# Log-sigmoid and key exit from PSUM on ScalarE, keys left unscaled, one square of x on VectorE, rank-16 rows multiplied from PSUM

## The diff under test

ScalarE reads the keys out of PSUM by a plain Copy, so they stay without the factor of the RMS norm; the factor's square is used instead where the attention scores of GLA (`rc2`) and the values of the state (`rb2`) are scaled. In the head loop min(z, 0) is made on ScalarE as Relu(-z - b), and VectorE takes it with its sign turned in the subtraction. VectorE squares and sums the third of five tiles of x. The rank rows are copied from PSUM as one, and multiplied by the spread factor read from PSUM instead of from `rb`. The spread factor's last 32 columns go to bank 4 instead of bank 0. Only renamings and the same replacement of `rc` by `rc2` are left out below.

```diff
@@ -197,7 +197,7 @@
         a1T = sb("a1T", [STACK, T])
-        rb = sb("rb", [P, T])
+        rb2 = sb("rb2", [P, T])
         vst, vst_part = twin("vst", "vst_part", [P, T])
@@ -279,6 +279,8 @@
         Dtot, Fsum, eS = sm[:, 170:174], sm[:, 174:176], sm[:, 176:177]
+        rc2 = sm[:, 182:187]
+        neg_b_a = sm[:, 187:191]
         ss2, r2, t2, r2half, r2sq = (sm[0:ROWS, a:a + 1] for a in range(177, 182))
...
@@ -461,7 +463,7 @@
                                x_cols(k, 0, TH, a), k == 0, k == KC - 1)
-                    if a == 1 and h == HEADS_B - 1 and k % 2:
+                    if a == 1 and h == HEADS_B - 1 and k % 2 and k < KC - 1:
                         mm.then_inc(unit_done, 1)
@@ -472,6 +474,8 @@
                                    start=True, stop=True)
+                    if a == 0 and h == HEADS_B - 2:
+                        mm.then_inc(unit_done, 1)
                 mm.then_inc(z_done, 1)
@@ -483,17 +487,19 @@
             pe.wait_ge(cst_in, 16)
             for j in range(NT):
                 n = NTOK[j]
-                mm = pe.matmul(ps[:, 2, j * P:j * P + n] if j < 4 else ps[:, 0, TH:TH + n],
+                if j == 4:
+                    pe.wait_ge(kb_ok, 1)
+                mm = pe.matmul(ps[:, 2, j * P:j * P + n] if j < 4 else ps[:, 4, TH:TH + n],
                                rc[0:n, j:j + 1].broadcast_to([n, P]), ident[0:n, 0:n], start=True, stop=True)
             mm.then_inc(rbc_done, 1)
             for h, bank in enumerate(KB_BANK):
                 if h == 1:
                     pe.wait_ge(rbc_ok, 1)
+                    pe.wait_ge(a1_ok, 3)
                 if h >= 2:
                     pe.wait_ge(kb_ok, h - 1)
                 mm = keys_b(h, 1, bank)
-                if h < HEADS_B - 1:
-                    mm.then_inc(kb_done, 1)
+                mm.then_inc(kb_done, 1)
                 if h == 1:
                     pe.wait_ge(wa2_ok, 2)
                     pe.wait_ge(a1s_ok, 1)
@@ -780,21 +786,33 @@
             high_parts(U_KB + 4)
             x_high(1)
 
-            for j in range(NT):
+            for j in (0, 1, 3, 4):
                 n = NTOK[j]
-                if j % 2 == 0:
+                if j in (0, 3, 4):
                     act.wait_ge(xk_in[j // 2], 16)
                 scratch = (big3, big2, big1)[j // 2][0:n, (j % 2) * D:(j % 2 + 1) * D]
                 ins = act.activation(scratch, xk_raw[0:n, j, :], ACT.Square, accum_out=ss[0:n, j:j + 1])
             link(ins)
+            act.wait_ge(sq_ok, 1)
             inverse_root(rc, ss, 1.0 / D, rraw_ok)
-            act.wait_ge(rbc_done, 1)
-            act.activation(rb[:, 0:512], ps[:, 2, :], ACT.Copy)
-            act.activation(rb[:, 512:T], ps[:, 0, TH:TH + T - 512], ACT.Copy).then_inc(rbc_ok, 1)
+            def keys_read(h, a, bank):
+                act.activation(kT[:, h, a * TH:(a + 1) * TH], ps[:, bank, 0:TH], ACT.Copy).then_inc(kb_ok, 1)
+
+            act.wait_ge(kb_done, HEADS_B)
+            for h in range(HEADS_B):
+                keys_read(h, 0, 4 + h)
+            act.wait_ge(nb_ok, 1)
+            act.wait_ge(a1_ok, 3)
+            act.activation(rb2[:, 0:512], ps[:, 2, :], ACT.Square)
+            act.activation(rb2[:, 512:T], ps[:, 4, TH:TH + T - 512], ACT.Square).then_inc(rbc_ok, 1)
             high_parts(U_QB + 2)
 
             for h in range(HEADS_B):
+                act.wait_ge(kb_done, HEADS_B + h + 1)
+                keys_read(h, 1, KB_BANK[h])
                 act.wait_ge(z_done, h + 1)
+                act.activation(halves(la[:, h, :]), ps[:, 0:2, 0:TH], ACT.Relu, scale=-1.0, bias=neg_b_a[:, h:h + 1])\
+                    .then_inc(z_min, 1)
                 link(act.activation(halves(th[:, 0, :]), ps[:, 0:2, 0:TH], ACT.Abs, bias=b_a(h)))
                 ins = act.activation(th[:, 0, :], th[:, 0, :], ACT.Exp, scale=-1.0)
                 ins.then_inc(z_abs, 1)
@@ -889,7 +907,7 @@
                 act.activation(by_h(att_hi[0:n, j, :])[:, :, 0:OWN], by_h(ps[0:n, 3 + j, 0:4 * OWN]), ACT.Copy,
-                               scale=rc[0:n, j:j + 1]).then_inc(atthi_ok, 1)
+                               scale=rc2[0:n, j:j + 1]).then_inc(atthi_ok, 1)
             act.activation(zeros_of(att_hi), ones[:, :].rearrange("p (j h n) -> p j h n", j=NT - 1, h=HEADS_B), ACT.Copy,
@@ -1044,8 +1062,13 @@
             dve.wait_ge(wa2_ok, 1)
             dve.tensor_tensor(wa2s[64:STACK, :], wa2[64:STACK, :], wa2s[64:STACK, :].bitcast(F32), ALU.subtract)\
                 .then_inc(wa2_ok, 1)
+            dve.wait_ge(xk_in[1], 16)
+            link(dve.tensor_tensor(big2[:, 0:D], xk_raw[:, 2, :], xk_raw[:, 2, :], ALU.mult))
+            dve.tensor_reduce(ss[:, 2:3], big2[:, 0:D], AX.X, ALU.add).then_inc(sq_ok, 1)
+            dve.tensor_scalar(neg_b_a, col[:, C_BA:C_BA + HEADS_B], -1.0, None, ALU.mult).then_inc(nb_ok, 1)
             dve.wait_ge(rraw_ok, 1)
             link(refine(ss, 1.0 / D, rc, t5))
+            dve.tensor_tensor(rc2, rc, rc, ALU.mult)
             dve.tensor_scalar(rq, r_own, DK ** -0.5, None, ALU.mult)
             dve.tensor_scalar(rhalf, r_own, 0.5, None, ALU.mult)
             dve.tensor_scalar(rquart, r_own, 0.25, None, ALU.mult).then_inc(r_ok, 1)
@@ -1070,25 +1093,16 @@
                 dve.tensor_scalar(kst[:, OWN:ROWS], G[:, 0, OWN:ROWS], -1.0, Fsum[:, 0:1], ALU.mult, ALU.add)
                 dve.tensor_scalar(kst[:, 0:OWN], G[:, 0, 0:OWN], -1.0, Fsum[:, 1:2], ALU.mult, ALU.add).then_inc(st_e, 1)
 
-            def rank_read(a):
-                c = slice(a * TH, (a + 1) * TH)
-                dve.tensor_tensor(a1T[:, c], ps[0:STACK, a, 0:TH], rb[0:STACK, c], ALU.mult).then_inc(a1_ok, 1)
-
-            def keys_read(h, a, bank):
-                c = slice(a * TH, (a + 1) * TH)
-                dve.tensor_tensor(kT[:, h, c], ps[:, bank, 0:TH], rb[:, c], ALU.mult).then_inc(kb_ok, 1)
-
-            dve.wait_ge(rbc_ok, 1)
             dve.wait_ge(unit_done, U_A1 + 1)
-            rank_read(0)
-            rank_read(1)
-            dve.wait_ge(a1_ok, 2)
+            dve.tensor_copy(halves(a1T[:, :]), ps[0:STACK, 0:2, 0:TH]).then_inc(a1_ok, 1)
+            dve.wait_ge(a1_ok, 1)
+            dve.wait_ge(rbc_done, 1)
+            for a, b, r in ((0, 4 * P, ps[0:STACK, 2, :]), (4 * P, T, ps[0:STACK, 4, TH:TH + T - 4 * P])):
+                dve.tensor_tensor(a1T[:, a:b], a1T[:, a:b], r, ALU.mult).then_inc(a1_ok, 1)
+            dve.wait_ge(a1_ok, 3)
             dve.tensor_copy(a1s, a1T[:, :]).then_inc(a1hi_ok, 1)
             dve.wait_ge(a1hi_ok, 1)
             dve.tensor_tensor(a1s[32:48, :], a1T[32:48, :], a1s[32:48, :].bitcast(F32), ALU.subtract).then_inc(a1s_ok, 1)
-            dve.wait_ge(kb_done, HEADS_B)
-            for h in range(HEADS_B):
-                keys_read(h, 0, 4 + h)
             low_parts(U_WV + 1)
 
 
@@ -1096,19 +1110,12 @@
             dve.wait_ge(cst_in, 16)
             sect = ((0, OWN_S + S0, S1), (PRE_S, S1, T))
             for h in range(HEADS_B):
-                if h < HEADS_B - 1:
-                    dve.wait_ge(kb_done, HEADS_B + h + 1)
-                else:
-                    dve.wait_ge(unit_done, U_KB + 4)
-                keys_read(h, 1, KB_BANK[h])
                 if h < 2:
                     low_parts(U_QB + h + 1)
-                dve.wait_ge(z_abs, h + 1)
-                dve.tensor_scalar(halves(la[:, h, :]), ps[:, 0:2, 0:TH], b_a(h), 0.0, ALU.add, ALU.min)\
-                    .then_inc(z_min, 1)
                 dve.wait_ge(z_min, h + 1)
                 dve.wait_ge(z_ln, h + 1)
-                dve.tensor_tensor(la[:, h, :], la[:, h, :], th[:, 1, :], ALU.subtract).then_inc(la_ok, 1)
+                dve.scalar_tensor_tensor(out=la[:, h, :], in0=la[:, h, :], scalar=-1.0, in1=th[:, 1, :], op0=ALU.mult,
+                                         op1=ALU.subtract).then_inc(la_ok, 1)
                 dve.wait_ge(la_ok, h + 1)
                 dve.tensor_tensor_scan(G[:, h, 0:OWN], ones[:, 0:OWN], la[:, h, 0:OWN], 0.0, ALU.mult, ALU.add)
                 dve.tensor_tensor_scan(G[:, h, OWN:ROWS], ones[:, 0:OWN_S], la[:, h, OWN:ROWS], 0.0, ALU.mult, ALU.add)
@@ -1131,12 +1138,13 @@
             dve.wait_ge(unit_done, U_WV + 1)
-            dve.tensor_tensor(halves(vst[:, :]), ps[:, 6:8, 0:TH], halves(rb[:, :]), ALU.mult).then_inc(vst_ok, 1)
+            dve.tensor_tensor(halves(vst[:, :]), ps[:, 6:8, 0:TH], halves(rb2[:, :]), ALU.mult).then_inc(vst_ok, 1)
             low_parts(U_KV + 3)
...
             dve.wait_ge(exp_ok, 1)
+            dve.wait_ge(kb_ok, 2 * HEADS_B)
             for b in range(NBLK):
...
```

More of the change, by code:

```diff
@@ L313, in layer_program @@
             sem(n) for n in ("sc_done", "sc_ok", "mx_ok", "p_ok", "se_ok", "pt_done", "pt_ok", "oa_done", "oa_ok"))
-        on_ok, os_ok, oa_in = sem("on_ok"), sem("os_ok"), sem("oa_in")
+        on_ok, os_ok, oa_in, nb_ok, sq_ok = sem("on_ok"), sem("os_ok"), sem("oa_in"), sem("nb_ok"), sem("sq_ok")
         gate_th, gate_ok = sem("gate_th"), sem("gate_ok")
@@ L1227, in _ @@
```

(4 more changed lines are left out.)

## What the kernel has to compute

```python
def _mix_projections(h, w_in, w_a2, b_a, g_q, g_k):      # h = rmsnorm(x)
    qa, ka, va, qb, kb, vb, rb, a1, ga, gb = jnp.split(h @ w_in, SPLIT_POINTS, axis=-1)
    ...
    kb = kb.reshape(B, T, N_HEADS_B, DK_B)                  # 4 heads of 128
    z = (a1 @ w_a2 + b_a).astype(jnp.float32)               # a1 has rank 16
    log_a = (jax.nn.log_sigmoid(z) / GATE_TAU).reshape(B, T, N_HEADS_B, DK_B)
...
def _gla(q, k, v, log_a, s0):
    cum = jnp.cumsum(gb, axis=2)                            # of log_a, in blocks of 16
    ...
    q_in, k_in, k_out = qb * jnp.exp(cum), kb * jnp.exp(-cum), kb * jnp.exp(last - cum)
    att = jnp.einsum('bnthd,bnshd->bnhts', q_in, k_in) * causal
    ...
```

## Baseline

| what | value |
|---|---|
| two runs | 291.61 and 304.51 us, median 298.06 us |
| profiled execution: its time, and the span of its slowest core | 291.56 us, 289.8 us |
| TensorE busy | 260.6 us (90%) |
| VectorE busy | 237.4 us (82%) |
| ScalarE busy | 202.9 us (70%) |
| chain that ended last, by engine | TensorE 43%, VectorE 30%, DMA 17%, ScalarE 2% |
| bytes moved by DMA, mean rate over the span | 75.15 MB, 259 GB/s |

### Its profile

The page is one execution under the profiler, slowest core; times in us unless marked ns, Lnnn a source line. Parts: engine busy times, 40 slices in busy tenths (PEclk is TensorE's granted clock), DMA queues, the critical chain, the costliest instruction groups (busy, mean ns, idle before and its releaser), DMA issues.

```text
span 289.8 us, 4070 instructions; the slowest of 8 cores (288.4 to 289.8 us)
## 1 busy us (share of the span) xinstructions
PE 260.6 (90%) x1470; PEld 186.7 (64%) x1470; DVE 237.4 (82%) x364; ACT 202.9 (70%) x322; POOL 11.9 (4%) x25
## 2 busy tenths in 40 slices
PE   0389897999989899989999999999999999999981
PEld 0379897866546569556988995655566556666640
DVE  1565269999999969999926579999999999999961
ACT  1748554889897798989526469678777787777740
POOL 0004000000010000000105000010000000000000
PEclk9999999999999999999999999999999999999998
DMA  6999998674797996499990899999999999999701
GB/s 113 316 316 338 306 342 225 202 197 155 205 260 230 287 282 200 153 254 338 325 251 12 189 299 329 333 339 318 332 316 328 329 328 328 332 316 339 252 21 38
DMA packets 21124, 75.15 MB, mean 259 GB/s; under 512 B 2826, under 2 KB 2980, under 8 KB 20976
## 3 DMA queue, kind: packets, MB, share of 16 engines
q1 hardware_dynamic: 19984, 71.92, 80.1%
q0 software_dynamic: 1120, 2.97, 3.3%
HBM read 74.18 MB, written 0.55 MB: 258 GB/s over the span
## 4 chain that ended last, share of the span: by engine, by line
PE 43%; DVE 30%; DMA 17%; SPq 2%; ACT 2%; issue 2%; POOL 1%; DVEq 0%; ACTq 0%
PE ps L422 14%; PE ps L423 12%; PE ps L424 12%; DVE w_lo L1005 11%; DMA kv<-w_units 7%; DMA xk_raw<-x_tok 5%; DMA sth<-state_half 5%; DVE big L1116 2%; SPq L369 2%; ACT work L881 1%; DVE work L1206 1%; DVE big L1107 1%; DVE big L1111 1%; DVE xa_lo L1005 1%; DVE kp_lo L1005 1%
## 5 line engine op out<-in xcount | busy, mean ns | idle before, releaser
L1005 DVE TENSOR_TENSOR w_lo<-w_raw,w_hi 128x1024 fp32r<-128x1024 f32 x66 | 78.3, 1218 | 8.1 <-ACT w_hi L755 7.9
L755 ACT ACTIVATE w_hi<-w_raw 128x1024 fp32r<-128x1024 f32 x66 | 67.0, 1050 | 11.7 <-DMA w_raw<-w_units 8.9
L422 PE MATMUL ps<-w_hi,xa_hi 128*68 128x512 f32 (+2 forms) x120 | 44.8, 374 | 5.4 <-DVE w_lo L1005 3.7
L424 PE MATMUL ps<-w_hi,xa_lo 128*68 128x512 f32 (+2 forms) x120 | 43.5, 362 | 0.0
L422 PE MATMUL ps<-w_hi,glaq_r 128*68 128x512 f32 x96 | 38.1, 397 | 1.7 <-DVE glaq_r L1339 1.0
L424 PE MATMUL ps<-w_hi,glaq_r 128*68 128x512 f32 x96 | 37.7, 393 | 0.0
L423 PE MATMUL ps<-w_lo,xa_hi 128*68 128x512 f32 (+2 forms) x92 | 33.9, 368 | 0.0
L423 PE MATMUL ps<-w_lo,glaq_r 128*68 128x512 f32 x70 | 27.5, 393 | 0.0
L422 PEld LDWEIGHTS ps<-w_hi,xa_hi 128*68 128x68 f32 (+1 forms) x120 | 17.2, 143 | 15.6 <-DVE w_lo L1005 6.0
L424 PEld LDWEIGHTS ps<-w_hi,xa_lo 128*68 128x68 f32 (+1 forms) x120 | 17.1, 143 | 7.5
L422 PEld LDWEIGHTS ps<-w_hi,glaq_r 128*68 128x68 f32 x96 | 13.3, 138 | 11.0 <-issue 1.6
(11 more groups left out here) (326 smaller groups left out, 621.3 us busy)
## 6 DMA issues: line engine op xcount, KB each, us to landing
w_raw<-w_units SPq DMA_DIRECT2D x79, 512.0 KB, 10.9
xk_raw<-w_units SPq DMA_DIRECT2D x13, 512.0 KB, 12.2
xb_raw<-w_units SPq DMA_DIRECT2D x8, 512.0 KB, 12.3
xa_raw<-w_units SPq DMA_DIRECT2D x8, 512.0 KB, 12.8
qAT<-w_units SPq DMA_DIRECT2D x7, 512.0 KB, 10.4
kv<-w_units SPq DMA_DIRECT2D x6, 512.0 KB, 14.3
xk_raw<-x_tok SPq DMA_DIRECT2D x2, 1024.0 KB, 17.3
xa_raw<-x_t SPq DMA_DIRECT2D x2, 544.0 KB, 7.9
```

Source lines behind the costliest of these rows:

```text
L422: pe.matmul(out, left[0], right[0], start=first, stop=False)
L424: return pe.matmul(out, left[1], right[0], start=False, stop=last)
L755: act.activation(high_part(u), raw_part(u), ACT.Copy).then_inc(hi_ready, 1)
L1005: dve.tensor_tensor(low_part(u), raw_part(u), high_part(u).bitcast(F32), ALU.subtract)\
```

## Forecast, written ahead of the run

VectorE paces the head loop until ScalarE takes over, tied to a DMA-bound weight cast; of 4.7 us moved, 1.1 us counts, square and rank rows nothing: 291.6 - 1.1 = 290.5 us, range 287.5 to 294.5.

## Timing with the edit

Run time went down by 0.72%.

The changed kernel took 289.86 us (median of 11 runs) against 291.83 us (median of 10 runs of the kernel before). The ratio is 0.9928 with a 95% interval of 0.9908 to 0.9948, so 2.1 us less (1.5 to 2.7). The forecast was 1.1 us less. Both medians hold single disturbed runs, of up to 304.51 us; the ratio leaves those out. The profiled execution took 290.44 us; its spans by core run from 285.4 to 288.7 us (before: 288.4 to 289.8 us), so the cores now lie further apart.

The account below looks back on a forecast made before the run.

Parts of the forecast that it names:

- ScalarE sets the pace: Loop over four heads: ScalarE, starting at 41.0 us, ends its fourth logarithm at 54.2 us; about 1.1 of 4.7 us reaches the path.
- The way to slower: ScalarE's added 4.4 us in the loop delays its weight casts one for one, less VectorE's saving at the end: about 294 us.
- the size of a head on ScalarE: Head loop: Copy 0.4, Relu 0.7 and three operations of 2.1 us make 3.2 us per head, 3.3 with semaphores.
- I count nothing: Ahead of the loop: square on idle VectorE brings the root some 0.7 us forward, but loop start stays tied to the DMA.
- Nothing for the rank rows: Ahead of the head loop: the changed handling of the rank rows was counted as no gain.
- The last stretch: End of the kernel: waits 19.34 us on a weight transfer, which begins earlier if buffers come free earlier.

## Afterwards

### Why the prediction had the direction right and half the size

The prediction said: VectorE paces the loop over four heads; moving the key read and the minimum, 4.7 us, to ScalarE makes ScalarE the pace-setter, from its last weight cast ahead of the loop on, so that only 1.1 us reaches the path; the earlier root counts for nothing; 290.5 us in all. Measured were 289.86 us and a gain of 2.1 us (1.5 to 2.7).

**The main cause.** The gain of 2.1 us arises at the end of the loop, which came 2.2 us earlier in the mean of the eight cores (57.60 to 55.36 us), after which the later stages shifted almost unchanged. It has three parts and a loss. (1) Before, VectorE could enter the loop only when all small constants had landed, and the loop ended 15.85 us later on every core. ScalarE doesn't stand behind that wait, so the change took the first steps of the loop out of it; no term of the prediction has this wait. With the minimum alone put back on VectorE the loop was tied to the constants again and ended 14.6 us behind them on seven of eight cores. The kernel before with only that wait put behind the loop, and no work moved, ended the loop 1.44 us earlier and took 0.9968 of the time (0.9946 to 0.999). Some 0.4 us of this is an earlier landing of x in that run, which leaves 1.1 us: about half of the gain. (2) With the wait gone VectorE's loop ended 16.30 us after the first product for z; with key reads and minimum on ScalarE it is 15.42 us where TensorE sets the pace: 0.9 us for the 4.7 us of work taken from VectorE. (3) The square on VectorE brought the root, and with it the first product for z, 0.6 us forward. (4) Some 0.5 us of that is lost again in the mean, as on half the cores ScalarE ends later than TensorE would. The parts add to 1.1 + 0.9 + 0.6 - 0.5 = 2.1 us, against 2.2 us. They come from one profiled execution of each kernel, so a few tenths of a us in each are open.

**ScalarE sets the pace: right on half the cores.** On cores 0, 1, 3 and 4 the loop ended 15.7 us after ScalarE's weight cast. On the other four TensorE was last, 15.4 us after its first product for z, with 3.27 us per head (24 products for the keys of the next head and two for z). The prediction had no such bound in its sum. The two lie so close that which one binds changes from core to core with the arrival of a weight unit. With the loop's key reads alone back on VectorE the loop ended 15.48 us after the first product for z on all eight cores, and the kernel took 0.9899 of the time before (0.9849 to 0.9949), which doesn't tell it from the changed kernel. The way to slower that the prediction named, casts of ScalarE pushed back by the added work, did not come about: its first weight cast behind the loop started at 53.0 us in the mean, against 54.9 us before.

**The step that failed: the size of a head on ScalarE.** The prediction took 3.3 us per head, the busy times of five operations and a margin. Measured are 3.1 us. Half of the difference is the margin, which wasn't needed, and half is overlap: the Copy of 0.38 us is followed after 0.28 us and the Relu of 0.71 us after 0.59 us, ahead of their ends. Over four heads that is 0.8 us. With the arrival that the prediction used, a cast starting at 40.01 us, the loop would by this estimate end at 40.01 + 15.72 = 55.73 us, 2.0 us ahead of the 57.75 us of before. That this is close to the measured gain is in part the luck of the core chosen: on the others the cast started 17.6 to 19.1 us ahead of the old end of the loop, so 15.72 us would give from 1.8 to 3.3 us, and where it gives most TensorE ends last. The Trainium skill ("ScalarE: Activation LUTs", section "What ACT_TABLE_LOAD costs") states that back-to-back ACTIVATEs overlap by about 93 ns; the trace agrees, with 0.10 us at the Copy and 0.12 us at the Relu. The operations that need the result of the one just before them show no overlap: the absolute value of 0.72 us is followed after 0.75 us.

**"I count nothing" for the square: wrong.** The 0.7 us by which the root comes earlier was right (3.60 to 2.90 us from the landing of x), but the loop was not tied to the weight transfer alone. With the square put back on ScalarE all eight cores ended the loop 15.41 to 15.44 us after the first product for z, which follows the root, so there the root's delay counts in full. The time of that kernel, 0.9957 (0.9923 to 0.9991), doesn't tell it from the changed one; the constant difference in the trace shows the bound. Nothing for the rank rows was right: the first product for z follows the spreading of the root over the partitions by 7.57 us before and after.

**The last stretch: misread, without effect on the sum.** The prediction said that the last stretch waits 19.34 us on a weight transfer. That row is how long the transfer was under way, while the engines worked on. What it cost is seen on ScalarE of that core, which got the unit (`kv`) after 0.20 us of idle time:

```profile
274.98 1.06 ACT L755 ACTIVATE w_hi<-w_raw 128x1024 fp32r<-128x1024 f32 x1 [0.60 <-DMA w_raw<-w_units]
276.25 1.06 ACT L755 ACTIVATE w_hi<-kv 128x1024 fp32r<-128x1024 f32 x1 [0.20 <-DMA kv<-w_units]
```

From the loop's end to the end of the span that core took 232.0 us and the other seven 231.4 to 231.5 us. On core 0, one of these seven, ScalarE waited just as long for `kv`, 0.19 us, but not ahead of the cast before it, so the 0.6 us between the cores is put down to the 0.60 us wait in the first of these rows, for another unit; no run tests this. In the changed kernel one core, another one, took 232.1 us.

### What to carry to other kernels

Ask first what a loop hangs on: on every core, take its end less each moment that could have released it, and the difference that is the same everywhere names the bound; a single core, or the busy time saved, doesn't tell. Moving work to an idle engine can pay less by the work than by a wait that the work no longer stands behind, so look at what the old engine waited for ahead of the loop. And compare variants at the same arrivals: with four small copies returned to the relieved engine the loop ended 0.7 us earlier, but transfers that came earlier in that execution account for nearly all of it.

### What the runs showed of the hardware

The clock of TensorE fell behind gaps of less than 2 us, though not always: with the square on ScalarE, gaps of 1.79, 1.44 and 1.53 us ahead of the products that spread the root over the partitions were followed by a granted clock of 0.50 to 0.60 in stretches of 2 us for some 4 to 6 us, and it took 1.5 to 3 us more from the spreading to the first product for z, while a gap of 1.57 us on core 3 of the same run, and gaps of 1.49 and 1.52 us in the kernel before, were followed by a granted clock of 1.00 and the usual 7.57 us. The length of the gap alone doesn't tell; what else decides stays open. The Trainium skill ("TensorE: Matmul & The Clock Gate", section "Part 1: The HAM clock gate (the "warmup" mystery)") gives two levels, 1.2 and 2.4 GHz; the rows agree in the ratio: 0.23 us from one product of 272 columns to the next at a granted clock of 0.50, and 0.13 us at 1.00.
